# Own tokens' chunks first: a new order of the weights at the start of a two-layer trunk on four cores

## The chip, the cores and the metric

The kernel runs on one Trainium2 chip with 8 cores. The program is launched on all 8, but only the even ones work (`partition_id() % 2 < 1`): four cores, each with 64 of the 256 tokens. The time is that of the slowest core, in microseconds (us). There is no exchange between the cores; each reads all weights, 354.6 MB.

## The reference, cut to what matters

```python
proj = x @ w_in
z, xbc, dt, q, k, v, ga, gb = jnp.split(proj, IN_SPLITS, axis=-1)
xbc = jax.nn.silu(causal_depthwise_conv(xbc, conv_w, conv_b))
xs, bm, cm = jnp.split(xbc, ...)              # X, B and C
dt = jax.nn.softplus(dt + dt_bias)
y = ssd_chunked(xh, dt, a, bm, cm)            # C B^T, decayed, times X
y = (y + d_skip * xh) * silu(z), normed by groups
y_att = sliding_window_sink_attention(q, k, v, sinks)
merged = sigmoid(ga) * (y_ssd @ w_pa) + sigmoid(gb) * (y_att @ w_pb)
x  = layer_norm(alpha * x + merged @ w_o)
x  = layer_norm(alpha * x + swiglu(x))
```

All is float32, with D_MODEL 2048, 256 tokens, 8 state groups. A core computes the outputs of its own 64 tokens. For these it needs z, q, the gates and C of its own tokens only (C with the three tokens ahead, for the convolution), but dt, B and X of all 256 tokens of its window, and keys and values of 128.

## The kernel before, in words

The weights come as one stream of 343 chunks of 128 x 2048 float32 (1.05 MB; dt's is smaller, as are the last ones). They are read in the order in which TensorE uses them, mostly two chunks to a load of 2.10 MB, into `ring`, which holds ten chunks. A load begins when TensorE has freed its place (`begin_load`, line 476; `free` from `load_plan`). Loads 0 to 5 and then the even ones are issued by SP, the odd ones from 7 by GpSimd (POOL).

`schedule()` (line 122) writes one list of steps, and each engine walks that list and does its own part of every step, in that order. The kinds of chunks:

- *wide* chunks (own tokens, plain float32): 4 matmuls of 512 columns (the trace counts each of them twice and shows x8), line 589. They are numbered (w, k): q has w = 0 and 1, z follows. `lights(n)` puts n wide chunks into the list.
- *tall* chunks (g, f), six to a group g: f = 0 is B, f = 1 is C, f = 2 to 5 are X. B and X take all 256 tokens at the precision of a split: ScalarE rounds half of the chunk into `w_hi` (line 804), VectorE subtracts it and writes the rest into `w_lo` in place (line 1087), and TensorE multiplies both (lines 626 and 628, 16 matmuls of each kind). The step of this work is `tall_split`. C takes the own tokens only, plain float32, without a split (line 646, 16 matmuls, x32 in the trace).
- *dt* (into `y_ps`) and eight *kv* chunks (keys and values), both split too (`dt_split`, `kv_split`).

A tall chunk is followed by its `convolve` step: for B and X ScalarE copies the low half out of PSUM into `low` (line 821), VectorE adds it into `proj` (967); for C VectorE copies (964). Then VectorE does four taps (973, 980) and ScalarE SiLU (835), into `b_act`, `c_act` or `x_act`. The tall banks of PSUM alternate.

The order at the start: six wide chunks; `x_split` (the window `x_raw` of 256 tokens is split into `x_hl`, lines 794 and 1078); dt; kv 0 and one wide chunk, and so on to kv 7; then the groups. In a group each tall chunk is followed by two wide chunks or so (`LIGHTS`). The step sizes (`step_sizes`, lines 928 to 951, some 20 dependent small operations on VectorE) come in (0, 0), ahead of the split of (0, 2). Other small steps, such as scores, turns (transposes, line 548) and `y` (line 727), hang on places (g, f) in the table `extra`.

`x_own` holds the 67 tokens that the wide and C chunks use. VectorE copies it out of `x_raw` (line 1038), and TensorE's first wide chunk waits for that copy. SP first issues `pack` (constants and small parameters), then `x_raw` (2.10 MB), then load 0.

Of the kernel before, what the change touches and what calls it, by code (L numbers as in the profile page):

```python
# [10 lines left out]
ALU = mybir.AluOpType  # L11
AX = mybir.AxisListType

P = 128
# [3 lines left out]
SEQ = 256  # L18
# [6 lines left out]
SSD_HEADS = 64  # L25
# [52 lines left out]
PART_K = 2 * KT // PARTS  # L78
FIRST_LIGHTS = 6
LIGHTS = [13, 13, 13, 13, 12, 12, 11, 11]  # L80

# [35 lines left out]
def schedule():  # L117
# [23 lines left out]

    lights(FIRST_LIGHTS)
    add("x_split")
    add("dt_split")
# [37 lines left out]
    for g in range(SSD_GROUPS):  # L182
        for f in range(FEATS):
            add("tall", g, f, chunk=True)

            following = {0: (g, 2), 1: None, FEATS - 1: (g + 1, 0)}.get(f, (g, f + 1))
            if f and following and following[0] < SSD_GROUPS:
                add("tall_split", *following)
            add("convolve", g, f)
            for kind, details, turns in extra[g, f]:  # L190
                add(kind, *details, turns=turns)
            if f == 0:
                add("tall_split", *following)
            lights(LIGHTS[g] * (f + 1) // FEATS - LIGHTS[g] * f // FEATS)

# [50 lines left out]
def load_plan(chunk_steps):  # L246
# [5 lines left out]
    total = len(cols)  # L252
    lone = set(range(total - len(LAST_COLS) - 1, total))
    loads, held, chunk, at, begin = [], [], 0, 0, 0
# [22 lines left out]
def hybrid_trunk(nc, a, out):  # L277
# [6 lines left out]
    with ExitStack() as ctx:  # L284
# [181 lines left out]
        def wait_half_free(eng, index, m):  # L466
# [3 lines left out]
            elif index:  # L470
                wait_chunk(eng, split_chunks[index - 1][1])

        def hidden_round(r):
            return sum(HIDDEN_ROUNDS[:r]), HIDDEN_ROUNDS[r]
# [60 lines left out]
        def _(pe):  # L535
# [24 lines left out]
            def wide_chunk(c, w, k):  # L560
                last = k == WIDE_CHUNKS[w] - 1
                if w == W_Q and k == 0:
                    pe.wait_ge(x_own_ready, 1)
                if k == 0 and w >= 2 and w not in (W_O, W_O + 1, W_DOWN, W_DOWN + 1):
# [69 lines left out]
            def tall_chunk(c, g, f):  # L634
                n = FEATS * g + f
                if n < 2:
                    pe.wait_ge(kv_taken, n + 1)
                else:
                    pe.wait_ge(proj_taken, n - 1)
# [10 lines left out]
                split_products(bank, P, "tall", g, f)  # L650

            for kind, c, t, details in steps:
                if kind == "dt":
# [4 lines left out]
                elif kind == "dt_turn":  # L658
# [3 lines left out]
                    for m in range(2):  # L662
                        mm = pe.transpose(turn(t)[:, SSD_HEADS * m:SSD_HEADS * (m + 1)], proj[0:SSD_HEADS, P * m:P * (m + 1)],
                                          ident[0:SSD_HEADS, 0:SSD_HEADS])
                    mm.then_inc(turn_done, 1)
                elif kind == "kv":
                    for m in range(2):
                        k = 2 * details[0] + m
# [34 lines left out]
                elif kind == "scores_cb":  # L703
                    g = details[0]
                    pe.wait_ge(conv_act, FEATS * g + 2)
                    begin_turn(t)
                    for m in range(2):
                        mm = pe.matmul(turn(t)[:, OWN * m:OWN * m + OWN], b_act[:, g % 2, P * m:P * m + P], c_act[:, g % 2, :],
                                       start=True, stop=True)
                    mm.then_inc(turn_done, 1)  # L710
                elif kind == "x_turn":
                    g, f = details
                    pe.wait_ge(conv_act, FEATS * g + f + 3)
                    turn_tiles(t, [x_act[:, f % 2, P * m:P * m + P] for m in range(2)])
# [70 lines left out]
        def _(act):  # L785
# [4 lines left out]
            for kind, c, t, details in steps:  # L790
# [24 lines left out]
                elif kind == "convolve":  # L815

                    g, f = details
                    n = FEATS * g + f
                    if f != 1:
# [3 lines left out]
                    if f == 0:  # L823
                        dst = b_act[:, g % 2, :]
                    elif f == 1:
                        dst = c_act[:, g % 2, :]
                    else:
                        dst = x_act[:, f % 2, :]
                    if f < 2 and g >= 2:
                        wait_turn(act, turn_of["scores_cb", g - 2])  # L830
# [79 lines left out]
        def _(dve):  # L910
# [42 lines left out]
            def convolve(g, f):  # L953

                n = FEATS * g + f
                taps = [feat[:, F_CONV + CONV_TAPS * n + tap:F_CONV + CONV_TAPS * n + tap + 1] for tap in range(CONV_TAPS)]
                bias = feat[:, F_BIAS + n:F_BIAS + n + 1]
                if n:
                    dve.wait_ge(conv_done, n)
                else:  # L960
                    wait_turn(dve, turn_of["dt_turn",])
                if f == 1:
                    wait_chunk(dve, chunk_of["tall", g, f])
                    V.tensor_copy(proj[:, 0:REACH + OWN], tall_ps[:, n % 2, 0:REACH + OWN]).then_inc(proj_taken, 1)
# [71 lines left out]
            dve.wait_ge(consts_landed, 16)  # L1036
            dve.wait_ge(x_landed, 16)
            V.tensor_copy(x_own[:], x_raw[:].rearrange("p n k t -> p (n k) t")[:, :, SEQ - OWN - REACH:SEQ]).then_inc(x_own_ready, 1)
            for kind, c, t, details in steps:
                if kind == "dt_sum":  # L1040
                    dve.wait_ge(dt_low, 1)
                    V.tensor_tensor(proj[0:SSD_HEADS], y_ps[0:SSD_HEADS, 0:SEQ], low[0:SSD_HEADS, 0, :], ALU.add
                                    ).then_inc(dt_summed, 1)
# [254 lines left out]
```

## Time and profile before

| | us |
|---|---|
| median of three runs | 982.36 (976.63 to 983.52) |
| the profiled execution, whole | 975.63 |
| its span on the slowest core (core 4) | 973.9 |
| TensorE busy | 858.1 |
| VectorE busy | 328.4 |
| ScalarE busy | 233.0 |
| weights and inputs moved | 354.57 MB, mean 364 GB/s |

The span is the time between the first and the last instruction of the slowest core; 1.7 us of the execution lie around it. A row of the timeline gives start and length in us, the engine, the line of the kernel, output and inputs, shapes, the count of merged instructions, and in brackets the idle time of the engine ahead of it with what ended it. PE is TensorE, DVE VectorE, ACT ScalarE.

### The profile page before, as it was taken

The numbers are of one execution on the slowest core, as the hardware profiler recorded it, in microseconds if no ns is written. First come the engines' busy times: TensorE is split into PE (matmuls) and PEld (weight loads), VectorE is DVE, ScalarE is ACT, GpSimd is POOL, SyncE is SP. The second block draws the span as 40 slices with busy tenths as digits, with TensorE's granted clock in tenths as the row PEclk, the third lists the DMA queues.
The fourth block names the chain that finished last, engine by engine and source line by source line (L and its number), as shares of the span: only waits on it lengthen the run. The fifth ranks groups of instructions, "written<-read, shape, count | busy, mean of one in ns | idle before, by whom it ended". The sixth has DMA issues, their size and how long they took to land.

```text
span 973.9 us, 10642 instructions; the slowest of 8 cores (6.7 to 973.9 us)
## 1 busy us (share of the span) xinstructions
PE 858.1 (88%) x4520; PEld 451.9 (46%) x4520; DVE 328.4 (34%) x524; ACT 233.0 (24%) x332; POOL 46.4 (5%) x97
## 2 busy tenths in 40 slices
PE   3898999999999899999999998879777777777776
PEld 1455666665666576666666643322222222332222
DVE  2355645646647248555574621010000000000001
ACT  2344423534444325442342410001000000000000
POOL 1000000000000000000000000000000000000000
PEclk9999999999999979999999999979999999999998
DMA  8999798887797858888878899999999999999994
GB/s 359 424 428 413 286 340 343 329 333 294 306 366 282 324 192 332 307 341 313 321 296 335 332 397 430 426 404 426 429 427 428 430 427 427 427 428 429 427 428 179
DMA packets 25183, 354.57 MB, mean 364 GB/s; under 512 B 2800, under 2 KB 2800, under 8 KB 3504
## 3 DMA queue, kind: packets, MB, share of 16 engines
q1 hardware_dynamic: 13392, 186.38, 47.1%
q0 software_dynamic: 11744, 167.52, 42.9%
q8 instruction: 36, 0.59, 0.2%
q14 instruction: 11, 0.09, 0.0%
HBM read 353.36 MB, written 0.52 MB: 363 GB/s over the span
## 4 chain that ended last, share of the span: by engine, by line
PE 61%; DMA 33%; DVE 3%; issue 1%; ACT 1%; SPq 0%; DVEq 0%
DMA ring_sb<-weights 33%; PE wide_ps L589 28%; PE tall_ps L626 15%; PE tall_ps L628 7%; PE tall_ps L646 3%; PE turn_ps L548 1%; PE y_ps L727 1%; PE tall_ps L673 1%; PE tall_ps L674 1%; PE turn_ps L701 1%; PE tall_ps L675 1%; DVE w_lo_sb L1087 1%; ACT w_hi_sb L804 0%; PE turn_ps L745 0%; PE y_ps L626 0%
## 5 line engine op out<-in xcount | busy, mean ns | idle before, releaser
L626 PE MATMUL tall_ps<-x_hl_sb,w_hi_sb 128*128 128x512 f32 x640 | 232.8, 406 | 4.1 <-DVE w_lo_sb L1087 3.9
L589 PE MATMUL wide_ps<-ring_sb,x_t_sb 128*64 128x512 f32 (+1 forms) x768 | 163.2, 569 | 43.8 <-DMA ring_sb<-weights 41.9
L628 PE MATMUL tall_ps<-x_hl_sb,w_lo_sb 128*128 128x256 f32 x640 | 180.3, 282 | 0.0
L1087 DVE TENSOR_TENSOR w_lo_sb<-ring_sb,w_hi_sb 128x1024 fp32r<-128x1024 f32 (+1 forms) x98 | 117.6, 1214 | 178.0 <-ACT w_hi_sb L804 177.5
L589 PE MATMUL wide_ps<-ring_sb,x_own_sb 128*64 128x512 f32 x640 | 148.7, 606 | 18.0 <-DMA ring_sb<-weights 18.0
L626 PEld LDWEIGHTS tall_ps<-x_hl_sb,w_hi_sb 128*128 128x128 f32 x640 | 121.0, 189 | 64.1 <-issue 35.3
L804 ACT ACTIVATE w_hi_sb<-ring_sb 128x1024 fp32r<-128x1024 f32 (+1 forms) x98 | 100.9, 1047 | 117.0 <-PE tall_ps L628 63.2
L589 PEld LDWEIGHTS wide_ps<-ring_sb,x_t_sb 128*64 128x64 f32 x768 | 52.0, 138 | 151.2 <-DMA ring_sb<-weights 73.9
L628 PEld LDWEIGHTS tall_ps<-x_hl_sb,w_lo_sb 128*128 128x128 f32 x640 | 121.6, 190 | 0.0
L589 PE MATMUL wide_ps<-ring_sb,hidden_t_sb 128*64 128x512 f32 (+2 forms) x368 | 81.7, 592 | 22.4 <-DMA ring_sb<-weights 22.4
L589 PEld LDWEIGHTS wide_ps<-ring_sb,x_own_sb 128*64 128x64 f32 x640 | 42.9, 138 | 98.9 <-issue 94.3
L481 POOL DMA_DIRECT2D ring_sb<-weights x82 | 43.5, 530 | 899.4 <-PE wide_ps L589 674.0
L1162 DVE TENSOR_TENSOR hidden_sb<-gate_h_sb,wide_ps 128x512 f32<-128x512 f32 (+1 forms) x6 | 3.9, 642 | 207.3 <-PE wide_ps L589 207.3
L980 DVE SCALAR_TENSOR_TENSOR conv_sb<-proj_sb,pack_sb,conv_sb 128x255 f32<-128x255 f32 (+1 forms) x144 | 64.8, 450 | 5.1
L589 PE MATMUL wide_ps<-ring_sb,y_t_sb 128*64 128x512 f32 x256 | 59.6, 611 | 4.7 <-DMA ring_sb<-weights 4.0
L589 PEld LDWEIGHTS wide_ps<-ring_sb,hidden_t_sb 128*64 128x64 f32 x368 | 25.3, 140 | 78.3 <-issue 41.6
L1014 DVE BATCH_NORM_STATS2 quad_tuples_sb<-wide_ps 128x6 f32<-128x512 f32 x4 | 2.8, 698 | 143.3 <-PE wide_ps L589 143.3
L646 PEld LDWEIGHTS tall_ps<-x_own_sb,ring_sb 128*128 128x128 f32 x256 | 32.4, 209 | 9.8 <-issue 9.8
L646 PE MATMUL tall_ps<-x_own_sb,ring_sb 128*128 128x67 f32 x256 | 33.6, 295 | 3.3 <-DMA ring_sb<-weights 3.3
L589 PE MATMUL wide_ps<-ring_sb,merged_t_sb 128*64 128x512 f32 x128 | 31.0, 617 | 6.0 <-DMA ring_sb<-weights 5.3
L589 PEld LDWEIGHTS wide_ps<-ring_sb,y_t_sb 128*64 128x64 f32 x256 | 17.6, 139 | 39.2 <-issue 32.3
L887 ACT ACTIVATE hidden_t_sb<-turn_ps 128x512 f32<-128x512 f32 (+1 forms) x6 | 3.4, 561 | 131.4 <-PE turn_ps L548 131.4
(165 smaller groups left out, 520.9 us busy)
## 6 DMA issues: line engine op xcount, KB each, us to landing
ring_sb<-weights SPq DMA_DIRECT2D x85, 2048.0 KB, 17.9
ring_sb<-weights POOLq DMA_DIRECT2D x79, 2048.0 KB, 16.3
x_raw_sb<-x_win SPq DMA_DIRECT2D x1, 2048.0 KB, 8.3
ln_par_sb<-ln_rows SPq DMA_DIRECT2D x1, 2048.0 KB, 17.3
ring_sb<-weights SPq DMA_DIRECT2D x1, 1600.0 KB, 25.0
ring_sb<-weights SPq DMA_DIRECT2D x1, 1024.0 KB, 19.3
ring_sb<-weights POOLq DMA_DIRECT2D x1, 1024.0 KB, 17.7
ring_sb<-weights POOLq DMA_DIRECT2D x1, 512.0 KB, 13.7
```

Of the source, the lines that this page charges most:

```text
L481: eng.dma_start(ring[:, at:at + width], src).then_inc(landing(n), 16)
L548: mm = pe.transpose(turn(t)[:, P * n:P * n + P], tile, ident[:])
L589: mm = pe.matmul(wide(w)[OWN * j:OWN * j + OWN, first:first + n], stationary(w, PER * k + i), weights[:, at:at + n], start=k == 0 and i == ...
L626: pe.matmul(bank, hi[:, cols], x.rearrange("p o t -> p (o t)"), start=m == 0 and k == 0, stop=False, skip_group_check=True)
L628: mm = pe.matmul(bank[:, 0:SEQ], lo[:, cols], x[:, 0, :], start=False, stop=m == 1 and k == KT // 2 - 1, skip_group_check=True)
L646: mm = pe.matmul(bank[:, 0:REACH + OWN], weights[:, P * k:P * k + P], x_own[:, k, :], start=k == 0, stop=k == KT - 1)
L673: pe.matmul(tall_ps[:, n, :], x[:, 0, :], hi[:, cols], start=k == 0, stop=False)
L674: pe.matmul(tall_ps[:, n, :], x[:, 0, :], lo[:, cols], start=False, stop=False)
L675: mm = pe.matmul(tall_ps[:, n, :], x[:, 1, :], hi[:, cols], start=False, stop=k == KT - 1)
L804: A(w_hi[:, m, 0:cols.stop - cols.start], weights[:, cols], ACT.Copy).then_inc(hi_done, 1)
L980: ins = V.scalar_tensor_tensor(acc, u, taps[tap], acc, ALU.mult, ALU.add)
L1087: V.tensor_tensor(lo_of(chunk_of[chunk])[:, cols], weights[:, cols], w_hi[:, m, 0:n].bitcast(F32), ALU.subtract).then_inc(lo_done, 1)
```

## The change

The order of the steps at the start is new. One wide chunk, then eight times one wide chunk and one C chunk, with their convolutions; the split of the 256 tokens stands behind the fourth C chunk. Behind them come dt, the keys and the groups as before, but the groups have no C chunk any more: (g, 1) is a place with small steps and wide chunks only. `LIGHTS` goes from 98 to 95 wide chunks over the groups (9 instead of 6 come ahead of dt), and each group now has two behind each place, the last group one behind (7, 0).

`x_own` gets an input and a DMA of its own (0.55 MB), the first that SP issues. Load 0 holds only chunk 0; the pack goes behind it, the window behind load 2. `c_act` has a place for each group. The counts of finished convolutions go by a new table `conv_index`, since C's come first. dt's sum goes to a tile `dt_proj` of its own. TensorE waits, ahead of the first kv chunk, until all eight C chunks have been copied out of PSUM.

```diff
-FIRST_LIGHTS = 6
-LIGHTS = [13, 13, 13, 13, 12, 12, 11, 11]
+LIGHTS = [12, 12, 12, 12, 12, 12, 12, 11]
...
-    lights(FIRST_LIGHTS)
-    add("x_split")
+    lights(1)
+    for g in range(SSD_GROUPS):
+        lights(1)
+        add("tall", g, 1, chunk=True)
+        add("convolve", g, 1)
+        if g == SSD_GROUPS // 2 - 1:
+            add("x_split")
     add("dt_split")
     add("dt", chunk=True)
     add("kv_split", 0)
...
-            add("tall", g, f, chunk=True)
-
             following = {0: (g, 2), 1: None, FEATS - 1: (g + 1, 0)}.get(f, (g, f + 1))
+            if f != 1:
+                add("tall", g, f, chunk=True)
             if f and following and following[0] < SSD_GROUPS:
                 add("tall_split", *following)
-            add("convolve", g, f)
+            if f != 1:
+                add("convolve", g, f)
...
-    lone = set(range(total - len(LAST_COLS) - 1, total))
+    lone = {0} | set(range(total - len(LAST_COLS) - 1, total))
...
-        c_act = sbuf("c_act", 2, OWN)
+        c_act = sbuf("c_act", SSD_GROUPS, OWN)
...
-            sp_eng.dma_start(pack[:], a["pack"]).then_inc(consts_landed, 16)
-            sp_eng.dma_start(x_raw[:].rearrange("p n k t -> p (n k t)"), a["x_win"]).then_inc(x_landed, 16)
+            sp_eng.dma_start(x_own[:].rearrange("p k t -> p (k t)"), a["x_own"]).then_inc(x_own_ready, 16)
...
                 if not by_pool(n):
                     begin_load(sp_eng, n)
+                if n == 0:
+                    sp_eng.dma_start(pack[:], a["pack"]).then_inc(consts_landed, 16)
+                if n == 2:
+                    sp_eng.dma_start(x_raw[:].rearrange("p n k t -> p (n k t)"), a["x_win"]).then_inc(x_landed, 16)
...
                 elif kind == "kv":
+                    if details[0] == 0:
+                        pe.wait_ge(proj_taken, SSD_GROUPS)
```

The order on TensorE at the start, before (589 are wide chunks, x4 for each; 626 and 628 begin dt):

```order
L589 MATMUL wide_ps<-ring_sb,x_own_sb 64x512 x24
L626 MATMUL y_ps<-x_hl_sb,w_hi_sb 128x512
L628 MATMUL y_ps<-x_hl_sb,w_lo_sb 128x256
```

And after, where the last C chunk (655, once 646) stands directly ahead of dt (635):

```order
L598 MATMUL wide_ps<-ring_sb,x_own_sb 64x512 x8
L655 MATMUL tall_ps<-x_own_sb,ring_sb 128x67 x16
L598 MATMUL wide_ps<-ring_sb,x_own_sb 64x512 x4
...
L598 MATMUL wide_ps<-ring_sb,x_own_sb 64x512 x4
L655 MATMUL tall_ps<-x_own_sb,ring_sb 128x67 x16
L635 MATMUL y_ps<-x_hl_sb,w_hi_sb 128x512
L637 MATMUL y_ps<-x_hl_sb,w_lo_sb 128x256
```

Eight C chunks with their wide chunks have moved ahead of dt.

VectorE ahead of dt's split, after (975, 984 and 991 are one C chunk's convolution, 1096 the split):

```order
L975 COPY proj_sb<-tall_ps 128x67
L984 TENSOR_SCALAR conv_sb<-proj_sb,pack_sb 128x64
L991 SCALAR_TENSOR_TENSOR conv_sb<-proj_sb,pack_sb,conv_sb 128x64 x3
L1096 TENSOR_TENSOR w_lo_sb<-ring_sb,w_hi_sb 128x576 x2
```

Before, the split of the tokens stood there:

```order
L1038 COPY x_own_sb<-x_raw_sb 128x1072
L1078 TENSOR_TENSOR x_hl_sb<-x_raw_sb,x_hl_sb 128x8x256 x2
L1087 TENSOR_TENSOR w_lo_sb<-ring_sb,w_hi_sb 128x576 x2
```

So dt's split now comes behind a convolution.

TensorE between (0, 0) and (0, 2), before:

```order
L589 MATMUL wide_ps<-ring_sb,x_own_sb 64x512 x8
L646 MATMUL tall_ps<-x_own_sb,ring_sb 128x67 x16
L589 MATMUL wide_ps<-ring_sb,x_own_sb 64x512 x8
```

And after:

```order
L598 MATMUL wide_ps<-ring_sb,x_own_sb 64x512 x16
```

The C chunk is gone from between the wide chunks; the same holds in each group.

## Rows read from the trace of the kernel before

**Rows 1.** Span and mean granted clock of each core.

```profile
core 4: 973.9 us, clock 0.978
```

**Rows 2.** Busy time by stretch, core 4; last: clock, DMA share, GB/s.

```profile
core 4: us, PE busy (x) PEld busy (x) DVE busy (x) ACT busy (x) POOL busy (x), PEclk, DMA share, GB/s
16.00:80.00 64.00, 59.27 (x251) 31.53 (x252) 25.24 (x22) 22.04 (x24) 2.82 (x5) 1.00 1.01 427
150.00:550.00 400.00, 394.22 (x2279) 258.40 (x2276) 230.55 (x376) 162.78 (x237) 15.84 (x30) 0.99 0.82 313
550.00:590.00 40.00, 39.05 (x246) 18.92 (x245) 12.07 (x21) 6.24 (x12) 2.11 (x4) 1.00 0.96 387
700.00:750.00 50.00, 37.90 (x168) 10.92 (x164) 0.69 (x1) 1.79 (x3) 2.63 (x5) 1.00 1.00 427
```

**Rows 3.** What TensorE waited for in the whole span, core 4.

```profile
PE wide_ps L589 <- DMA ring_sb<-weights: 91.7, 58, 16.3
```

**Rows 4.** Timeline of the start.

```profile
6.38 0.26 ACT L789 ACTIVATE exp_alog_sb<-pack_sb 128x64 f32<-128x64 f32 x1 [2.66 <-DMA pack_sb<-pack]
...
11.27 3.71 ACT L794 ACTIVATE x_hl_sb<-x_raw_sb 128x2048 fp32r<-128x2048 f32 x2 [4.64 <-DMA x_raw_sb<-x_win]
...
16.29 9.18 PE L589 MATMUL wide_ps<-ring_sb,x_own_sb 128*64 128x512 f32 x32 [16.29 <-DMA ring_sb<-weights]
...
25.98 3.65 PE L589 MATMUL wide_ps<-ring_sb,x_own_sb 128*64 128x512 f32 x16 [0.51 <-DMA ring_sb<-weights]
...
29.81 1.26 ACT L804 ACTIVATE w_hi_sb<-ring_sb 128x576 fp32r<-128x576 f32 x2 [14.82 <-DMA ring_sb<-weights]
...
31.43 0.47 PE L626 MATMUL y_ps<-x_hl_sb,w_hi_sb 128*128 128x512 f32 x1 [1.79 <-DVE w_lo_sb L1087]
```

**Rows 5.** Timeline between (0, 0) and (0, 2).

```profile
84.91 3.65 PE L589 MATMUL wide_ps<-ring_sb,x_own_sb 128*64 128x512 f32 x16
...
88.50 3.79 PE L646 MATMUL tall_ps<-x_own_sb,ring_sb 128*128 128x67 f32 x32
...
92.22 3.65 PE L589 MATMUL wide_ps<-ring_sb,x_own_sb 128*64 128x512 f32 x16
...
96.32 2.35 DVE L1087 TENSOR_TENSOR w_lo_sb<-ring_sb,w_hi_sb 128x1024 fp32r<-128x1024 f32 x2
...
97.68 0.47 PE L626 MATMUL tall_ps<-x_hl_sb,w_hi_sb 128*128 128x512 f32 x1 [1.81 <-DVE w_lo_sb L1087]
```

**Rows 6.** Timeline behind the C chunk of group 4.

```profile
342.13 7.06 PE L646 MATMUL tall_ps<-x_own_sb,ring_sb 128*128 128x67 f32 x32 [3.32 <-DMA ring_sb<-weights]
...
349.30 0.23 DVE L964 COPY proj_sb<-tall_ps 128x67 f32<-128x67 f32 x1 [1.41 <-PE tall_ps L646]
...
349.92 0.93 DVE L980 SCALAR_TENSOR_TENSOR conv_sb<-proj_sb,pack_sb,conv_sb 128x64 f32<-128x64 f32 x3
...
350.94 0.26 ACT L835 ACTIVATE c_act_sb<-conv_sb 128x64 f32<-128x64 f32 x1 [4.49 <-DVE conv_sb L980]
```

**Rows 7.** Timeline between (g, 0) and C, groups 1 and 4.

```profile
147.30 1.04 PE L548 MATMUL turn_ps<-ident_sb,q_sb_sb 128*128 128x128 f32 x8
...
152.68 2.00 ACT L804 ACTIVATE w_hi_sb<-ring_sb 128x1024 fp32r<-128x1024 f32 x2 [0.78 <-DMA ring_sb<-weights]
...
153.77 2.36 DVE L1087 TENSOR_TENSOR w_lo_sb<-ring_sb,w_hi_sb 128x1024 fp32r<-128x1024 f32 x2 [3.57 <-ACT w_hi_sb L804]
...
337.15 1.28 ACT L835 ACT_TABLE_LOAD   x1 [2.61 <-DVE conv_sb L980]
...
338.45 0.42 ACT L835 ACTIVATE b_act_sb<-conv_sb 128x256 f32<-128x256 f32 x1
```

**Rows 8.** Busy time by stretch and clock, core 4.

```profile
99.00:102.00 3.00, 3.00 (x11) 2.57 (x10) 2.22 (x6) 0.26 (x1) 0.00 (x0) 0.51 0.98 404
342.00:349.00 7.00, 6.87 (x32) 6.90 (x32) 2.36 (x2) 2.00 (x2) 0.00 (x0) 0.50 0.62 253
```

**Rows 9.** Timeline of core 2.

```profile
144.34 0.77 PE L626 MATMUL tall_ps<-x_hl_sb,w_hi_sb 128*128 128x512 f32 x1 [4.66 <-DVE w_lo_sb L1087]
```

More of the change, by code:

```diff
@@ L342, in hybrid_trunk @@
         cb = sbuf("cb", 2, OWN)
+        dt_proj = sbuf("dt_proj", SEQ)
         low = sbuf("low", 2, SEQ)
@@ L471, in wait_half_free @@
                 wait_chunk(eng, split_chunks[index - 1][1])
+        conv_index = {details: n for n, details in enumerate(s[3] for s in steps if s[0] == "convolve")}
         def hidden_round(r):
@@ L561, in wide_chunk @@
                 last = k == WIDE_CHUNKS[w] - 1
-                if w == W_Q and k == 0:
-                    pe.wait_ge(x_own_ready, 1)
                 if k == 0 and w >= 2 and w not in (W_O, W_O + 1, W_DOWN, W_DOWN + 1):
@@ L634, in tall_chunk @@
             def tall_chunk(c, g, f):
[L635 to L638, printed above, removed]
+                n = conv_index[g, f]
+                if n in (SSD_GROUPS, SSD_GROUPS + 1):
+                    pe.wait_ge(kv_taken, n - SSD_GROUPS + 1)
+                elif n > 1:
                     pe.wait_ge(proj_taken, n - 1)
@@ L650, in tall_chunk @@
                 split_products(bank, P, "tall", g, f)
+            pe.wait_ge(x_own_ready, 16)
             for kind, c, t, details in steps:
@@ L662, in _ @@
                     for m in range(2):
-                        mm = pe.transpose(turn(t)[:, SSD_HEADS * m:SSD_HEADS * (m + 1)], proj[0:SSD_HEADS, P * m:P * (m + 1)],
+                        mm = pe.transpose(turn(t)[:, SSD_HEADS * m:SSD_HEADS * (m + 1)], dt_proj[0:SSD_HEADS, P * m:P * (m + 1)],
                                           ident[0:SSD_HEADS, 0:SSD_HEADS])
@@ L704, in _ @@
                     g = details[0]
-                    pe.wait_ge(conv_act, FEATS * g + 2)
+                    pe.wait_ge(conv_act, conv_index[g, 0] + 1)
                     begin_turn(t)
                     for m in range(2):
-                        mm = pe.matmul(turn(t)[:, OWN * m:OWN * m + OWN], b_act[:, g % 2, P * m:P * m + P], c_act[:, g % 2, :],
+                        mm = pe.matmul(turn(t)[:, OWN * m:OWN * m + OWN], b_act[:, g % 2, P * m:P * m + P], c_act[:, g, :],
                                        start=True, stop=True)
@@ L712, in _ @@
                     g, f = details
-                    pe.wait_ge(conv_act, FEATS * g + f + 3)
+                    pe.wait_ge(conv_act, conv_index[g, f + 2] + 1)
                     turn_tiles(t, [x_act[:, f % 2, P * m:P * m + P] for m in range(2)])
@@ L817, in _ @@
                     g, f = details
-                    n = FEATS * g + f
+                    n = conv_index[g, f]
                     if f != 1:
@@ L825, in _ @@
                     elif f == 1:
-                        dst = c_act[:, g % 2, :]
+                        dst = c_act[:, g, :]
                     else:
                         dst = x_act[:, f % 2, :]
-                    if f < 2 and g >= 2:
+                    if f == 0 and g >= 2:
                         wait_turn(act, turn_of["scores_cb", g - 2])
@@ L1041, in _ @@
                     dve.wait_ge(dt_low, 1)
-                    V.tensor_tensor(proj[0:SSD_HEADS], y_ps[0:SSD_HEADS, 0:SEQ], low[0:SSD_HEADS, 0, :], ALU.add
+                    V.tensor_tensor(dt_proj[0:SSD_HEADS], y_ps[0:SSD_HEADS, 0:SEQ], low[0:SSD_HEADS, 0, :], ALU.add
                                     ).then_inc(dt_summed, 1)
@@ L1285 @@
             "x_win": window.reshape(P, -1),
+            "x_own": np.ascontiguousarray(window[:, :, SEQ - OWN - REACH:]).reshape(P, -1),
             "pack": np.concatenate([constants(core), feat, np.repeat(sinks, OWN, axis=0)] + vectors + [keys], axis=1),
```

7 lines of the change are left out of this document (2 added, 5 removed).

## The prediction

> **What bounds the kernel now.** I read the table of cores first, then the busy times by stretch, then what TensorE waited for, and last the timeline of the first 30 us and of the places that the edit touches. Only four cores work, and the slowest sets the time: core 4 with 973.9 us [rows 1]. The stretches show two regimes [rows 2]. From 16 to 80 us the DMA runs at 427 GB/s, all it has. From 150 to 550 us TensorE is busy for 394.2 of 400 us while the DMA moves 313 GB/s: there the weights are ahead, the ring is full, and a load is issued when TensorE frees its place. From about 550 us the DMA is again at full rate (387, then 427 GB/s) and TensorE is busy for only 37.9 of 50 us. TensorE's long total wait for weights (91.7 us, [rows 3]) is mostly of this last part. So the end is the moment at which TensorE has worked through the mixer, plus a tail at the rate of the DMA. A microsecond lost or won by TensorE before 550 us moves the end by one: the ring is full then, and the loads of the tail are issued by what TensorE frees.
>
> In the first 550 us TensorE loses little: the start (first matmul at 16.29 us), 0.51 and 1.79 us of waits before 32 us [rows 4], 1.81 us at 97.68 [rows 5], and some stalls later. So the most that any reordering of the same matmuls can give is the start.
>
> **The start.** Loads land one after another at a steady rate: the pack can be used at 6.38 us, the window at 11.27, the first pair of chunks at 16.29 [rows 4]. The window is 128 x 4096 x 4 B = 2.10 MB, and 4.89 us for it is 429 GB/s; I use 427, so 2.10 MB is 4.9 us and one chunk (1.05 MB) is 2.46. Ahead of the first matmul stand now 0.44 + 2.10 + 2.10 = 4.64 MB, after the change x_own's 0.55 and one chunk's 1.05 = 1.60 MB. That is 3.04 MB or 7.1 us less: TensorE starts at 9.2 us. The copy on VectorE goes too (it was hidden behind the first load). The pack, now behind chunk 0, lands at 10.2, and what needs it first is the first C chunk's convolution after 20 us.
>
> The next loads come in this order: the pack and load 1 (2.55 MB, landed at 15.1), load 2 (20.0), the window (24.9), load 3 (29.8), and then one each 4.9 us. A wide chunk takes 3.65 / 2 = 1.8 us, a C chunk 3.7 (88.50 to 92.22) [rows 5]. So TensorE finishes chunk 0 at about 12.8 (at the low clock 3.7 us), waits 2.3 us for load 1, takes 5.5 us for each pair of a wide and a C chunk at the high clock, and arrives before load 3: five of the seven microseconds are waited away again, and it starts load 3 at 29.8. From there a pair costs it 5.5 us against 4.9 of the DMA, and it never waits for a landing again. Six pairs (loads 3 to 8) end at 29.8 + 33.0 = 62.8 us. The window, moved on SP's queue past three loads of the ring, is wanted by the split of the tokens (3.71 us of ScalarE, [rows 4]) only behind the fourth C chunk at about 40.8 us, 16 us after it lands; the C chunks' convolutions that wait behind this split have 5.5 us each and need 2, so it costs nothing.
>
> **The hand-over to dt.** Behind the eighth C chunk comes dt, and nothing lies between them on TensorE. But ScalarE's and VectorE's orders have that C chunk's convolution ahead of dt's split. In the trace the chain behind a C chunk is: end at 349.19, VectorE's copy at 349.30, the taps until 350.85, SiLU at 350.94 for 0.26 [rows 6]. Then the split of half of dt, 29.81 to 31.43 = 1.62 us [rows 4]. Together 2.0 + 1.6 = 3.65 us with TensorE idle, so dt starts at 66.45. The new wait of the keys for the C chunks' copies out of PSUM ends long before, since dt's 5.6 us lie between.
>
> Where would it start with nothing won or lost? Now dt starts at 31.43 with 6 wide chunks behind it; after the change 9 wide and 8 C chunks are behind it: 31.43 + 3 x 1.8 + 8 x 3.7 = 66.4. So all that the early start gives is gone when dt begins: 0.0 us.
>
> **dt to the first X chunk.** The eight keys' chunks alternate with wide chunks as now (TensorE is busy there 59.3 of 64 us, [rows 2], the missing part being its waits before 32 us and small ones). Between tall chunk (0, 0) and (0, 2) stand now two wide, C, two wide chunks. The split of (0, 2) waits on VectorE for the convolution of (0, 0) and for the whole chain of step sizes: it is done at 97.55, and TensorE starts at 97.68, 12.77 us after it finished (0, 0) at 84.91 [rows 5]. Now 10.96 us of work cover this and 1.81 are idle. After the change the C chunk is gone and four wide chunks (7.3 us) cover it: 5.5 us idle, **+3.7**. The work was paid earlier, the chain hasn't become shorter.
>
> **The other groups.** Here too only four wide chunks and the small turns stand between (g, 0) and (g, 2), while ScalarE's and VectorE's orders hold the convolution, the turns' copies and then the split. From the end of (1, 0) at 147.1 to the end of the first half's split (153.77 + 1.18 = 154.95) it is 7.9 us, with 0.78 of it waited for [rows 7]. The cover will be 1.2 (turns) + 7.3 + 0.8 (scores) = 9.3 there. Later groups add a table load of 1.28 (337.15, SiLU at 338.45, [rows 7]) and lose ScalarE's copies of q: chain about 8.1, cover 8.6 to 11. They just hold. The last group has one wide chunk fewer ahead (11 for it): cover 0.4 + 5.5 against 6.2 to 7.5, **+1.0** (0.3 to 1.6). For the other six I take 0.5 in all, between 0 and 6 (1 us each if the chain is as long as the longest and the cover the shortest).
>
> What a table load costs decides here. The row has 1.28 us, and SiLU begins 1.30 us after the load did. The Trainium skill (ScalarE: Activation LUTs, "What ACT_TABLE_LOAD costs") counts a drain with each switch, 2.66 us in all; by that, an estimate of the page, the chain would be 9.4 us and two or three groups would idle some 0.8 us each, 2 us more in the sum. The row shows the engine at work again without such a drain, so I go by the row.
>
> **The clock.** An idle TensorE loses its clock: after the 1.81 us it stood at 0.51 from 99 to 102 us, 1.2 instead of 2.4 GHz [rows 8], some 1.6 us lost. After the 3.3 us stall at 342.13 the whole C chunk ran at 0.50 and took 7.06 instead of 3.7 us, 3.3 lost and more behind it, say 5 [rows 6, 8]. The new order has these idle stretches: before load 1 and load 3 (partly absorbed by the wait for load 3; 0 to 3.5, I take 1.5), before dt (1.6 to 5, take 1.7) and 5.5 instead of 1.8 us before (0, 2) (0 to 3.4 more, take 1.0). **+4.2**.
>
> **What may come back.** On core 2 TensorE was idle for 4.66 us until 144.34, waiting for a split [rows 9]; I take it that the chunk landed late. With slow C chunks first the weights get ahead by two to three loads before the keys begin, which makes such late landings rarer: -1 (0 to -8 on a core that had it; core 4, the slowest, had none there). The stalls at 325 and 342 on core 4 came with the ring long filled, and I see nothing in the edit that touches them.
>
> **Sum** against the profiled execution of 975.63 us (span 973.9): 0.0 + 3.7 + 1.0 + 0.5 + 4.2 - 1.0 = +8.4, so 984.0. The median of the runs, 982.36, is 6.7 us above that execution; with the same 8.4 it gives 990.8. I say **990**. A measurement of this kernel tells about 1%, 9.8 us, from no change, so this lies just inside it.
>
> **Rivals.**
> *The C chunks hold the clock down* (1002, +20). At the low clock a C chunk did not bring it back: the whole of 342 to 349 stayed at 0.50 though TensorE was busy for 6.87 of 7 us [rows 8]. The new order has eight of them in turn with single wide chunks just when the engine starts cold and with gaps. Each pair at half rate costs 5.5 us; two to three pairs more make +11 to +17 over the forecast, of which load 3's wait absorbs a part, hence +12. It decides from the second pair behind load 3 that still runs at half rate. Against it: the first four wide chunks take 9.18 us now where 7.3 would do at the full clock [rows 4], so only about one of them ran at half rate; wide chunks do bring it back. The Trainium skill (TensorE: Matmul & The Clock Gate, "What's actually happening") has a busy engine released to its full clock; by that rule the first pair would be enough and this rival would be dead, but the row at 342 shows an engine busy and not released.
> *The hand-over in all groups is short* (1002, +20 too). If ScalarE's copies and table load push the split behind the cover in six groups, each costs 1 us and often 1.7 of clock: +6 to +16 over the forecast, +12 as the middle.
> *It is faster* (975). The early start survives: if the C chunks' convolution doesn't hold up dt (3.65 gone) and the better lead takes the late landings away on the slowest core (the 5 us and the 5 us of clock of core 4 at 325 to 352 included), the sum is 8.4 - 3.65 - 1.7 - 10 = -7. It decides from a start of dt before 63 us. For it speaks that core 4's stalls are DMA's; against, that the order of ScalarE is fixed and shows the convolution ahead.
> *The edit does nothing*: TensorE's work is the same and the tail hides all (982). Against: the ring is full at 550 us.
>
> **Numbers.** Forecast 0.60 (its own range 984 to 997), clock 0.13, groups 0.12, faster 0.10, nothing 0.05. Range 977 to 1002. Faster by over 1% (below 972.5) 0.04; within 1% 0.49: a little over half of the forecast's share (0.34), most of "faster" (0.06), "nothing" (0.05), 0.04 of the two bad rivals; slower by over 1% 0.47: 0.26 of the forecast and 0.21 of the two bad rivals.
>
> **What would show it.** First matmul at 9 us; load 3's first matmul at 29.8; a wait of some 3.6 us before the first y_ps matmul at about 66 to 69 us; a wait of 5.5 us between (0, 0) and (0, 2), which ends at about 130 to 135; no C chunk behind it; a wait of 1 us in the last group; the tail as now. If dt starts before 65 us, or the wait before (0, 2) is below 4 us, I am wrong in the sum; if the granted clock in 30 to 60 us is far below 1, the first rival has it.

## The result: 1.2% slower, and the profile after

The changed kernel takes 994.43 us (median of 20 runs, 984.66 to 999.46), the kernel before 983.52 (970.32 to 990.25, 20 runs): ratio 1.012, 95% interval 1.0093 to 1.0148. The forecast was 990. Executions in which the cores of one die run longer at a lower clock, or that lie over 1.5% above the fastest of their kernel, are left out of the ratios and their intervals, while medians in us and the median cores below include them (without them a median core moves by 0.9 us at most). The profiled execution took 995.66 us. First the table of cores of the changed kernel, then the busy times of core 6 by stretch (last: granted clock, DMA share, GB/s) and its wait for weights:

```profile
core 0: 978.2 us, clock 0.976
...
core 2: 977.8 us, clock 0.987
...
core 4: 981.3 us, clock 0.975
...
core 6: 993.9 us, clock 0.972
```

```profile
16.00:80.00 64.00, 58.65 (x349) 44.49 (x347) 18.22 (x45) 8.63 (x15) 2.31 (x4) 0.84 0.95 401
80.00:150.00 70.00, 56.52 (x236) 30.92 (x236) 34.17 (x50) 23.58 (x27) 2.65 (x5) 0.92 0.82 317
150.00:550.00 400.00, 390.44 (x2190) 249.17 (x2189) 234.33 (x361) 169.53 (x243) 15.89 (x30) 0.99 0.81 307
```

```profile
PE wide_ps L598 <- DMA ring_sb<-weights: 95.3, 65, 8.5
```

Core 6 is 12 us behind the other three. Its first stretch ran at a mean clock of 0.84 where the view has 1.00 for core 4 before [rows 2] (somewhat less in truth, see below). The total wait for weights is hardly changed (95.3 against 91.7 us, [rows 3]), but these totals hold the wait for the first chunk, 8.5 and 16.3 us. Behind it the waits rose from 75.4 to 86.8 us. The timeline of its TensorE at the start, then all engines where dt begins, then TensorE around the split of (0, 2), then a late split in group 4 (ScalarE and TensorE), and TensorE in the last group and behind the mixer:

```profile
8.51 3.68 PE L598 MATMUL wide_ps<-ring_sb,x_own_sb 128*64 128x512 f32 x8 [8.51 <-DMA ring_sb<-weights]
14.50 2.37 PE L598 MATMUL wide_ps<-ring_sb,x_own_sb 128*64 128x512 f32 x8 [2.31 <-DMA ring_sb<-weights]
16.79 7.10 PE L655 MATMUL tall_ps<-x_own_sb,ring_sb 128*128 128x67 f32 x32
...
30.52 1.94 PE L598 MATMUL wide_ps<-ring_sb,x_own_sb 128*64 128x512 f32 x8
...
49.25 2.98 PE L598 MATMUL wide_ps<-ring_sb,x_own_sb 128*64 128x512 f32 x8 [1.91 <-DMA ring_sb<-weights]
...
67.81 0.23 DVE L975 COPY proj_sb<-tall_ps 128x67 f32<-128x67 f32 x1 [4.05 <-PE tall_ps L655]
...
69.39 0.26 ACT L847 ACTIVATE c_act_sb<-conv_sb 128x64 f32<-128x64 f32 x1 [5.33 <-DVE conv_sb L991]
69.55 1.24 ACT L816 ACTIVATE w_hi_sb<-ring_sb 128x576 fp32r<-128x576 f32 x2
70.25 1.43 DVE L1096 TENSOR_TENSOR w_lo_sb<-ring_sb,w_hi_sb 128x576 fp32r<-128x576 f32 x2 [0.90 <-ACT w_hi_sb L816]
...
71.16 0.77 PE L635 MATMUL y_ps<-x_hl_sb,w_hi_sb 128*128 128x512 f32 x1 [3.45 <-DVE w_lo_sb L1096]
...
114.23 3.68 PE L598 MATMUL wide_ps<-ring_sb,x_own_sb 128*64 128x512 f32 x8 [5.83 <-DMA ring_sb<-weights]
...
135.13 7.09 PE L598 MATMUL wide_ps<-ring_sb,x_own_sb 128*64 128x512 f32 x32
147.74 0.77 PE L635 MATMUL tall_ps<-x_hl_sb,w_hi_sb 128*128 128x512 f32 x1 [5.52 <-DVE w_lo_sb L1096]
...
381.39 2.00 ACT L816 ACTIVATE w_hi_sb<-ring_sb 128x1024 fp32r<-128x1024 f32 x2 [11.05 <-DMA ring_sb<-weights]
...
383.85 0.76 PE L635 MATMUL tall_ps<-x_hl_sb,w_hi_sb 128*128 128x512 f32 x1 [7.03 <-DVE w_lo_sb L1096]
...
547.70 0.47 PE L635 MATMUL tall_ps<-x_hl_sb,w_hi_sb 128*128 128x512 f32 x1 [0.56 <-DVE w_lo_sb L1096]
...
604.78 3.65 PE L598 MATMUL wide_ps<-ring_sb,y_t_sb 128*64 128x512 f32 x16 [0.78 <-DVE y_t_sb L1144]
```

The reader sees the early start (8.51 against 16.29, [rows 4]) waited away, two new waits at the places named (3.45 before dt, 5.52 before (0, 2)), and the lower clock: the C chunk at 16.79 took 7.10 us where one takes 3.8, and the first matmul behind each new wait 0.77 where 0.47 would do. From dt to (0, 2) core 6 took 76.6 us. Before it was 66.2 [rows 4, 5]; without the C chunk between (0, 0) and (0, 2) 62.5 would do. The 14.1 more are 3.7 of added wait, 5.83 of a late landing at 114.23, and 4.6 of half clock and small waits. Together with dt's start, 4.8 us later than an even exchange (71.16 against 66.4), that is 18.9 of the 20.0 us between the spans [rows 1]; behind (0, 2) each of the two cores had late landings of its own (7.03 us at 383.85 here, 3.32 at 342.13 before [rows 6]). The tail hasn't changed: 389.1 us from the matmul at 604.78 to the end, and 389.4 before, from this row of core 4:

```profile
584.46 5.37 PE L589 MATMUL wide_ps<-ring_sb,y_t_sb 128*64 128x512 f32 x24 [0.78 <-DVE y_t_sb L1135]
```

One row of core 6 is easily passed over: 1.91 us at 49.25, a wait for load 6, behind which the wide chunk took 2.98 us (1.94 at the full clock) and the C chunk 4.37 (3.79).

How long the clock can stay down is best seen on core 2, though its span is the shortest of the four. Timeline of its TensorE, changed kernel:

```profile
14.53 3.68 PE L598 MATMUL wide_ps<-ring_sb,x_own_sb 128*64 128x512 f32 x8 [2.23 <-DMA ring_sb<-weights]
18.14 7.10 PE L655 MATMUL tall_ps<-x_own_sb,ring_sb 128*128 128x67 f32 x32
25.17 3.68 PE L598 MATMUL wide_ps<-ring_sb,x_own_sb 128*64 128x512 f32 x8
28.78 7.10 PE L655 MATMUL tall_ps<-x_own_sb,ring_sb 128*128 128x67 f32 x32
35.81 3.68 PE L598 MATMUL wide_ps<-ring_sb,x_own_sb 128*64 128x512 f32 x8
39.42 4.35 PE L655 MATMUL tall_ps<-x_own_sb,ring_sb 128*128 128x67 f32 x32
```

Every pair lasts 10.6 us instead of 5.6 until 40 us, without a gap. The view of stretches prints clock 1.00 for 16 to 26 us here: it knows only recorded changes, and this core's first is at 40.6. Ahead of the first change, durations tell the clock. So this core's mean of 0.987 is too high, and so is the 1.00 of core 4 before, whose first four wide chunks took 9.18 us instead of 7.3 [rows 4].

### The profile page after: what moved, and what is told of

Same layout as the page of the kernel before. It is cut to its first block, busy times and chain, and to the rows that moved or that the text cites. A ratio compares the mean times of both kernels' runs of the same rounds, so it can differ in the third digit from the quotient of the medians.

```text
span 993.9 us, 10633 instructions; the slowest of 8 cores (6.8 to 993.9 us)
## 1 busy us (share of the span) xinstructions
PE 864.5 (87%) x4520; PEld 459.2 (46%) x4520; DVE 327.8 (33%) x523; ACT 232.6 (23%) x332; POOL 46.6 (5%) x97
## 4 chain that ended last, share of the span: by engine, by line
PE 54%; DMA 37%; DVE 4%; ACT 2%; issue 2%; SPq 0%; DVEq 0%; ACTq 0%
DMA ring_sb<-weights 37%; PE wide_ps L598 25%; PE tall_ps L635 15%; PE tall_ps L637 7%; PE tall_ps L655 2%; PE turn_ps L559 1%; DVE w_lo_sb L1096 1%; ACT w_hi_sb L816 1%; PE turn_ps L713 1%; DVE conv_sb L991 1%; PE y_ps L635 1%; PE y_ps L739 1%; PE tall_ps L685 0%; PE turn_ps L757 0%; PE tall_ps L687 0%
## 5 line engine op out<-in xcount | busy, mean ns | idle before, releaser
L598 PE MATMUL wide_ps<-ring_sb,x_own_sb 128*64 128x512 f32 x640 | 153.8, 620 | 18.6 <-DMA ring_sb<-weights 18.5
L598 PEld LDWEIGHTS wide_ps<-ring_sb,x_t_sb 128*64 128x64 f32 x768 | 55.7, 139 | 146.9 <-issue 97.5
L598 PEld LDWEIGHTS wide_ps<-ring_sb,hidden_t_sb 128*64 128x64 f32 x368 | 25.6, 136 | 77.9 <-issue 49.3
```

The source lines that it names most:

```text
L598: mm = pe.matmul(wide(w)[OWN * j:OWN * j + OWN, first:first + n], stationary(w, PER * k + i), weights[:, at:at + n], start=k == 0 and i == ...
```

## The experiments

"Median core" is the median over the spans of all four working cores in all timed runs of a kernel. It is needed because on a chip the slowest core is mostly the same one. Where a median core of the kernel before is given, it is from the same chip. Chance moves it: drawing the runs anew from those measured (an estimate) gives a difference of two median cores an interval of some 2 to 4 us either way.

**1. The change again.** No edit.

> The changed kernel once more, beside the next three, so that they are compared on one chip, and for the spans of each core. Theory (the early start is waited away before dt, and the C chunks are missing as cover before (0, 2)): ratio to the kernel before 1.012 again, first matmul at 8.5 to 9.1 us, dt's first matmul at 69 to 75 us against 66.4 that would be even, a wait of 5.5 us before (0, 2). Rival (one slow core alone makes it slower): cores 0, 2 and 4 would stand where they stand in the kernel before and only core 6 some 10 us above; by the theory all four stand 5 to 10 us above.

988.52 us, ratio 1.0052 (1.0011 to 1.0093). Medians of cores 0, 2, 4, 6: 979.6, 977.8, 977.8, 986.4; of the kernel before on this chip 968.3, 964.1, 970.3, 982.3. Median core 980.0 against 969.3. So all cores lose, by 11.3, 13.7, 7.5 and 4.1 us, and the one that was slowest before loses least: the ratio of the metric understates the change on this chip. The expected ratio of 1.012 did not come; that all four cores lose did, so it is not one slow core alone. The waits stand as in the profile after (3.45 before dt, 5.51 to 5.53 before (0, 2), on all cores).

**2. Two wide chunks ahead of dt** instead of between the last C chunks.

```diff
     for g in range(SSD_GROUPS):
-        lights(1)
+        if g < 6:
+            lights(1)
...
+    lights(2)
     add("dt_split")
```

> The wide chunks ahead of C chunks 6 and 7 stand behind them instead, so two wide chunks (3.6 us) cover the hand-over to dt. Theory: the wait of 3.4 us before dt's first matmul goes (0.3 us or less is left), and with it the clock at half rate behind it: 4 to 6 us faster than the changed kernel (989 to 991 where that has 994). Rival (the DMA or the clock decides, not this chain): the time is given back at the keys, and the end moves by less than 1 us.

986.36 us, ratio 1.0014 (0.9975 to 1.0054), median core 976.3: 3.7 us less than the change (estimated interval 0.8 to 6.9). Core 0's timeline, TensorE:

```profile
62.48 2.75 PE L600 MATMUL wide_ps<-ring_sb,x_own_sb 128*64 128x512 f32 x12
65.67 0.47 PE L637 MATMUL y_ps<-x_hl_sb,w_hi_sb 128*128 128x512 f32 x1 [0.44 <-DVE w_lo_sb L1098]
```

Of the 3.45 us 0.44 is left, and the first matmul takes 0.47, so the clock held too. Core 2 is the exception: behind a wait of 3.92 us for a landing at 50.5 it ran 30.7 us at half clock.

**3. Cover over the step sizes**: one more wide chunk behind each of three late places, five behind (0, 0).

```diff
-            lights(LIGHTS[g] * (f + 1) // FEATS - LIGHTS[g] * f // FEATS)
+            lights({(0, 0): 5, (3, 5): 1, (5, 5): 1, (6, 5): 1, (7, 5): 1}.get((g, f), 2))
```

> Three wide chunks more stand between (0, 0) and (0, 2), and (7, 0) has its second one; four places (g, 5) have one instead of two. Theory: the wait of 5.5 us before (0, 2) goes, with 6.8 us at half clock behind it, and the 0.6 us in the last group: 6 to 9 us faster than the changed kernel. Rival (the early wide chunks only eat the lead of the weights, and a late landing takes the place of the wait): 0 to 3 us faster, with new waits on the ring between 100 and 160 us.

983.69 us, ratio 0.9996 (0.9971 to 1.0021), median core 971.4: 8.6 us less than the change (estimated interval 4.9 to 12.0). Timeline of core 6:

```profile
133.77 12.24 PE L598 MATMUL wide_ps<-ring_sb,x_own_sb 128*64 128x512 f32 x56
146.38 0.47 PE L635 MATMUL tall_ps<-x_hl_sb,w_hi_sb 128*128 128x512 f32 x1 [0.37 <-DVE w_lo_sb L1096]
```

5.52 has become 0.37 here and the clock is full behind it (0.47). Two small waits are new on all cores, of 1.66 us at 416 to 429 and 1.43 at 566 to 578; the change's waits of some 0.57 us in (4, 0), at (4, 5) and in the last group are gone.

**4. The early start alone**: the kernel before with x_own's own load and the new order of the first loads, C chunks in the groups.

```diff
+            sp_eng.dma_start(x_own[:].rearrange("p k t -> p (k t)"), a["x_own"]).then_inc(x_own_ready, 16)
...
+                if n == 0:
+                    sp_eng.dma_start(pack[:], a["pack"]).then_inc(consts_landed, 16)
+                if n == 2:
+                    sp_eng.dma_start(x_raw[:].rearrange("p n k t -> p (n k t)"), a["x_win"]).then_inc(x_landed, 16)
```

> The kernel before with the early own tokens alone: x_own by its own DMA, load 0 with one chunk, the pack and the window behind loads 0 and 2, the order of the steps as before. Theory: the early start alone gives nothing, since dt needs the window's split, which now starts at 24.9 instead of 11.3 us: first matmul at 9, dt at 32.5 to 33.5 instead of 31.4, time 0 to +4 us against the kernel before. Rival (an earlier first matmul is an earlier end): -7 us.

990.11 us over all six runs, but 984.41 over the three that the ratio counts: 0.9966 (0.9878 to 1.0054). Median core 970.5 against 969.3. TensorE of core 0 starts at 8.92 and loses it again:

```profile
14.80 3.65 PE L590 MATMUL wide_ps<-ring_sb,x_own_sb 128*64 128x512 f32 x16 [2.20 <-DMA ring_sb<-weights]
19.69 3.65 PE L590 MATMUL wide_ps<-ring_sb,x_own_sb 128*64 128x512 f32 x16 [1.24 <-DMA ring_sb<-weights]
28.43 3.68 PE L590 MATMUL wide_ps<-ring_sb,x_own_sb 128*64 128x512 f32 x8 [5.09 <-DMA ring_sb<-weights]
32.80 0.77 PE L627 MATMUL y_ps<-x_hl_sb,w_hi_sb 128*128 128x512 f32 x1 [0.68 <-DVE w_lo_sb L1087]
```

dt begins at 32.80 instead of 31.43 [rows 4]. The expected -7 us of an early start did not come: without weights behind it, it is worth nothing that these runs can tell.

**5. Both covers** (edits of 2 and 3), twice, on two chips.

> Both covers at once: two wide chunks behind the last C chunk, ahead of dt, and seven instead of four between (0, 0) and (0, 2). Theory (the two waits and the clock behind them add up): the median span over the four cores was 980.0 us with the changed kernel, 976.3 and 971.4 with one cover each, 969.3 with the kernel before, so 967 to 969 now, 0.998 to 1.000 of the kernel before. Rival (the gains overlap, or the early start is worth its 7 us once the waits are gone): 971, or 962.

> The kernel with both covers again, beside the one with the late start, so that the two are compared on one chip. It had a ratio of 0.996 to the kernel before; 0.992 to 1.000 again, its first matmul at 8.8 us and dt at 65.4 to 65.8 us, or up to 5 us later on a core whose clock stays down at the start.

977.81 us, ratio 0.9962 (0.9913 to 1.0012), and 981.16 us, ratio 1.0014 (0.9977 to 1.005); median core 969.6 against 970.0 before, and 969.3 against 971.0. The 10.7 us that the change had cost are gone, and hardly more: 0.4 and 1.7 us under the kernel before are within chance. dt begins at 65.4 to 65.8 us on all cores in the first, 65.9 to 71.8 in the second. Late landings are there on three of the four cores of the first (2.99, 5.06 and 7.10 us between 103 and 112 us). Core 6 of the first:

```profile
103.50 3.68 PE L600 MATMUL wide_ps<-ring_sb,x_own_sb 128*64 128x512 f32 x8 [7.10 <-DMA ring_sb<-weights]
```

**6. Three wide chunks first**, then C chunks, four of them with a wide chunk behind; both covers.

```diff
-    lights(1)
+    lights(3)
     for g in range(SSD_GROUPS):
-        lights(1)
...
+        if g < 4:
+            lights(1)
+    lights(2)
```

> As the kernel with both covers, but with three wide chunks ahead of the first C chunk, the last four C chunks in a row. Theory on the clock (at half rate a C chunk doesn't bring it back, wide chunks do): the clock is up before the first C chunk on all cores, by 25 us at the latest, where some cores stood at half rate until 41 us; dt starts at 66 to 68 us on all cores instead of 69 to 75; 1 to 4 us faster than with both covers in the median core. Rival (it is chance, whichever chunks run): first clock rise spread between 11 and 41 us as before.

978.94 us, ratio 0.9948 (0.9911 to 0.9986), median core 969.3, the same as with both covers (969.6). The expectation held in its first step and missed in the rest: the clock was up by 20.3 us on all cores, ahead of the first C chunk, but fell again with the wait before load 3, and dt began at 67.9 to 74.4 us instead of 66 to 68. Core 4:

```profile
29.41 6.11 PE L657 MATMUL tall_ps<-x_own_sb,ring_sb 128*128 128x67 f32 x32 [2.70 <-DMA ring_sb<-weights]
35.45 3.68 PE L600 MATMUL wide_ps<-ring_sb,x_own_sb 128*64 128x512 f32 x8
39.06 7.10 PE L657 MATMUL tall_ps<-x_own_sb,ring_sb 128*128 128x67 f32 x32
46.09 3.68 PE L600 MATMUL wide_ps<-ring_sb,x_own_sb 128*64 128x512 f32 x8
```

**7. All C chunks in a row**: one wide chunk, eight C, eight wide; covers as in 5.

> As the kernel with both covers, but one wide chunk, then all eight C chunks in a row, then eight wide chunks. Theory on the clock: none of the C chunks brings it back, so they run at half rate, 7.1 us each, from 15 to 72 us, and the clock rises only in the wide chunks behind them; dt starts at about 88 us and the kernel is some 20 us slower than with both covers. Rival (any busy TensorE gets its clock back): up within the first two C chunks, 3.7 us for each after that, dt at 66 to 70 us, the same time as with both covers within 3 us.

1001.95 us (4 runs), ratio 1.0153 (1.0069 to 1.0237), median core 991.3: 22 us over both covers. Timeline and stretches of core 0:

```profile
14.72 53.91 PE L657 MATMUL tall_ps<-x_own_sb,ring_sb 128*128 128x67 f32 x256 [2.19 <-DMA ring_sb<-weights]
68.56 11.83 PE L600 MATMUL wide_ps<-ring_sb,x_own_sb 128*64 128x512 f32 x42
```

```profile
15.80:73.80 58.00, 58.00 (x263) 54.18 (x264) 15.58 (x42) 5.65 (x10) 1.24 (x2) 0.50 0.66 262
73.80:80.00 6.20, 6.20 (x32) 2.10 (x30) 0.00 (x0) 0.00 (x0) 0.53 (x1) 1.00 1.00 417
```

TensorE was busy for 58.00 of 58 us at 0.50, the 1.2 GHz level: until 68.56 with C chunks, 52.8 us of them, and then for 5.2 us with wide chunks. The clock rose only when wide chunks ran, on this core at 73.8. C chunks in a row do not bring it back; they keep it where it is full (10.93 us for three of them in experiment 10). The Trainium skill (TensorE: Matmul & The Clock Gate, "What's actually happening") has a busy engine come up to full clock; by that the row would read 1.00 for nearly all of it and the eight C chunks would have taken some 30 us (eight times 3.7, an estimate). The measurement decides, and it differs from the rule.

**8. The kernel before with one more wide chunk** between (0, 1) and (0, 2), one fewer behind (0, 5).

```diff
-            lights(LIGHTS[g] * (f + 1) // FEATS - LIGHTS[g] * f // FEATS)
+            lights(LIGHTS[g] * (f + 1) // FEATS - LIGHTS[g] * f // FEATS + {(0, 1): 1, (0, 5): -1}.get((g, f), 0))
```

> The kernel before with one more wide chunk between (0, 0) and (0, 2), taken from behind (0, 5). Theory: its wait of 1.8 us before (0, 2) and the half clock behind it (3.4 us of it on some cores) go: 2 to 3.5 us faster than the kernel before in the median core. Rival: nothing, since only the slowest core counts and that one waits for late landings: within 1 us.

987.52 us, ratio 1.0048 (1.0014 to 1.0082), median core 974.4 against 970.0: a miss. Cores 0 and 2 now waited 5.9 to 6.1 us for a landing near 100 us:

```profile
100.85 6.38 PE L589 MATMUL wide_ps<-ring_sb,x_own_sb 128*64 128x512 f32 x16 [6.12 <-DMA ring_sb<-weights]
```

Core 4 had no wait of over 0.5 us between 80 and 250 us, so there the cover did what it was to do, and its median fell from 965.5 to 963.1 while the other three rose. Why the late landings came isn't settled; a rival that nothing here excludes is that wide chunks used earlier take the lead of the weights.

**9. The late start in the new order**: both covers, but pack and window first, x_own copied from the window as before, load 0 with two chunks.

```diff
-            sp_eng.dma_start(x_own[:].rearrange("p k t -> p (k t)"), a["x_own"]).then_inc(x_own_ready, 16)
+            sp_eng.dma_start(pack[:], a["pack"]).then_inc(consts_landed, 16)
+            sp_eng.dma_start(x_raw[:].rearrange("p n k t -> p (n k t)"), a["x_win"]).then_inc(x_landed, 16)
```

> The kernel with both covers, but with the start of the kernel before: the pack and the window first, then load 0 with two chunks, own tokens copied out of the window by VectorE. Theory (the early start is waited away for loads 1 and 3, and its gaps cost clock): first matmul at 16.3 us instead of 8.8, no wait of over 1.5 us between it and dt, dt at 65 to 67 us as with the early start (65.4 to 65.8), and the end within 3 us of it, rather earlier. Rival (the early start is worth its 7 us in this order): dt at 72 us, 6 to 7 us slower than with both covers.

992.24 us (6 runs), ratio 1.0141 (1.0076 to 1.0206), median core 980.7: a miss of 11 us. dt began at 67.5 on core 6 alone, at 77.1 to 79.4 on the others. Core 0:

```profile
53.05 20.71 PE L654 MATMUL tall_ps<-x_own_sb,ring_sb 128*128 128x67 f32 x96 [2.14 <-DMA ring_sb<-weights]
```

Behind a wait of 2 us just ahead of them, three C chunks ran at half clock nearly throughout. The views of DMA issues (KB each, median us from issue to landing) of core 0, first 28 to 29 us, then 34 to 35, show why it waited:

```profile
ring_sb<-weights SPq DMA_DIRECT2D x1, 2048.0 KB, 24.3
...
ring_sb<-weights POOLq DMA_DIRECT2D x1, 2048.0 KB, 14.8
```

SP's load issued between 28 and 29 us landed at about 53, GpSimd's of 34.48 at 49.3: the younger load came first. The Trainium skill (DMA: Bandwidth & Descriptors, "Queues, rings and completion order") has each DMA engine go round between the queues that it has work for. Two queues then share the engines, and a load alone in its queue can pass one that stands behind others; these two rows agree.

**10. SP alone issues the first twelve loads**, in kernel 9 and in kernel 5.

```diff
-ALONE = 6
+ALONE = 12
```

> The kernel of e9_late_start with one number changed: SP alone issues the first twelve loads, where GpSimd issued loads 7, 9 and 11. In e9 three of four cores waited 2.1 to 2.3 us at 52.8 us for a landing, behind which the clock stood at half for 20 to 24 us and dt began at 77 to 79 us. Theory A: GpSimd's load 7, issued at 34.5 us while SP still had loads queued (28 us from issue to landing), took a share of the DMA engines from SP's older ones and landed out of order; then without it loads land in order, the wait at 52.8 us is 0 to 1 us, dt begins at 65 to 69 us on all four cores, and the median core is 8 to 11 us below e9's 980.7, so 970 to 973. Rival B: with the pack and the window first the C chunks simply catch up with the loads; then the wait at about 52.8 us stays at 2 us, dt stays at 77 to 79 us, and the median core at 979 to 982.

> The kernel of e5_both and e10_both_again with the same number changed: SP alone issues the first twelve loads. In e10 dt began at 69.3, 65.9, 66.2 and 71.8 us on cores 0, 2, 4 and 6, and core 6, the slowest, waited for a late landing at 100 to 120 us. Theory A (GpSimd's loads overtake SP's older ones at the start, nothing more): dt at 65.4 to 69 us, the median core within 2 us of 969.5, the late landings at 100 to 120 us as before, since they come with later loads; ratio 0.995 to 1.002. Rival (the shared queueing also makes those later ones): the waits above 2 us at 100 to 120 us are gone on the slowest core, and it is 3 to 6 us faster, ratio 0.990 to 0.995.

In kernel 9: 984.85 us, ratio 1.004 (1.0004 to 1.0075), median core 975.1 against 970.1 before, 5.6 less than 980.7. Core 0:

```profile
50.04 10.93 PE L654 MATMUL tall_ps<-x_own_sb,ring_sb 128*128 128x67 f32 x96
60.91 3.65 PE L597 MATMUL wide_ps<-ring_sb,x_own_sb 128*64 128x512 f32 x16
65.16 0.47 PE L634 MATMUL y_ps<-x_hl_sb,w_hi_sb 128*128 128x512 f32 x1 [0.60 <-DVE w_lo_sb L1097]
```

The wait is gone and the same three chunks take 10.93 instead of 20.71 us; dt begins at 64.7 to 65.7 on all four cores. So GpSimd's load beside SP's was the cause of that wait. The median core stayed 2 us above what was expected, since three cores now waited 4.35, 9.63 and 16.46 us for a split at 97 to 108 us (in experiment 9 core 6 waited 16.22 us at 110). In kernel 5: 979.79 us, ratio 0.9969 (0.9935 to 1.0004), median core 969.5: as the theory had it but for dt on core 2 (71.4 us), and the late landings stay (core 4, the slowest, waits 8.79 us until 108.67, core 0 has none). The rival, that GpSimd's share of the first loads makes those as well, falls.

## Why the prediction was right, by its steps

**What held.** The start (9.2 said; 8.5 to 9.1 measured), the wait for load 1 (2.3; 2.2 to 2.3), load 3's first matmul (29.8; 30.5 to 30.8 on three cores), the hand-over (3.65; 3.45), the wait before (0, 2) (5.5; 5.52 on every core), the unchanged tail. Giving each its cover back showed them as causes: experiment 2 took 3.0 us of idle time away and returned 3.7 on the median core, experiment 3 took 5.1 and returned 8.6. Half clock behind each wait went with it: dt's own matmuls took 1.3 to 2.7 us more in the change than before (1.7 said), and those behind (0, 2) lost 1.8 to 2.8 (from there to the next turn it was 7.4 to 8.4 us, and 5.63 at the full clock in experiment 3). Within chance that accounts for both. With both covers the median core is back where the kernel before has it.

**Worth of the early start.** Up to dt it is 0.0, as said: experiment 4 has it alone (+1.2, within chance), and in the new order the late start reached dt at the same 65 us once the loads landed in order (experiment 10). Behind dt the late start was 5.6 us slower (975.1 against 969.5), in waits near 100 us. Why is not known, so 0.0 is shown for the start of dt and not for the end.

**What was mis-sized.** The metric rose by 10.9 us where the sum had +8.4; on one chip the median core rose by 10.7. The term that was too small is the clock at the start, 1.5 of the +4.2: dt began at 69.3, 75.1, 69.1 and 71.2 us (cores 0, 2, 4, 6) instead of 66.45, so that part cost 2.7 to 8.7 us. The first rival, C chunks holding the clock down, thus was right as a mechanism: core 2 ran at half until 40 us, and experiment 7 shows it by itself. Its price of +20 came only where they stood in a row (991.3 against 970.0); with wide chunks between them the clock came back sooner or later. The 1.0 behind (0, 2) was about right: 1.8 to 2.8 lost on the four cores, against 0 to 1.6 before. The last group cost 0.56 instead of 1.0. The other groups had 0.60 and 0.18 us at 370 and 490 us on core 6 (0.5 said), but there TensorE waited for ScalarE's copy of a turn and not for the split; 0.58 at 417 stands at (4, 5), where no term was.

**What was wrong.** Two steps. First, "it never waits for a landing again" behind load 3: core 6, the slowest, waited 1.91 us for load 6 at 49.25, and with the clock behind it this made 3.5 of the 4.7 us by which its dt was late against 66.45. SP had issued that load between 30 and 31 us and it took 18.6 us to land; GpSimd's next one, issued at 36.49, took 14.8. The same load was waited for on core 2 in experiments 2 (3.92) and 3 (2.00). That GpSimd's load beside it is the cause is shown for experiment 9's order alone. Second, the step "come back, -1": slow C chunks first were to give the weights a lead and make late landings rarer. They came on one core or more in every order (2.36, 2.76 and 5.83 us between 107 and 119 us on three cores of the change, 7.10 and 8.79 in experiments 5 and 10), and neither the covers nor SP's queue moved them. In the trace of the kernel before only core 2 had one of over 2 us between 85 and 150 us (4.66 at 144.34, [rows 9]); one trace of each is too little to say that they became more frequent.

That 990 came within 4.4 us of 994.43 is in part luck: the clock at the start cost 2.7 to 8.7 us instead of 1.5, the late landings did not become rarer, and on the chip of experiment 1 the same change moved the metric by 4.5 us only.

**What stays open.** What makes a load land late. It happened most often between 95 and 137 us, but also later (7.03 us at 383.85 on core 6, in experiment 1 8.41 at 464.66 on core 0). Between 95 and 137 us it was neither the order of TensorE's chunks alone nor GpSimd's share of the first twelve loads; nothing else was tried.

## What to carry to other kernels

Work moved ahead of a dependent chain leaves the chain bare: count what stands between the chain's two ends after the move, and leave enough independent work there (here three wide chunks more over the step sizes and two ahead of dt took the loss back). An early first matmul is worth only what the loads behind it can follow. Behind a wait put work that brings the clock back, and not a row of C-like chunks (experiment 7 lost 22 us so); a finer order of the two kinds gained nothing (experiment 6).

## What the runs showed of the hardware

- C chunks (matmuls of 67 tokens) kept TensorE busy for 52.8 us, from 15.8 to 68.6, at 0.50 of its clock; it rose 5.2 us after wide chunks began. The same kind ran 11 us at 1.00 when it found the clock there (experiment 10).
- The length of a wait alone did not decide whether the clock fell: behind 1.91 us it did (core 6 of the change at 49.25, the wide chunk then took 2.98 us), behind 2.76 us it did not (core 4 at 107.67, a wide chunk in 1.94).
- On each chip one core is slower than the others: medians of the kernel before were 968.3, 964.1, 970.3, 982.3 on one, 980.7, 970.1, 965.5, 969.1 on another, 965.2, 969.9, 981.2, 970.3 on a third. A change that cost the four cores 11.3, 13.7, 7.5 and 4.1 us moved the metric by 4.5 us (experiment 1).
- With older loads in SP's queue, a load in GpSimd's queue, issued at least 5.4 us later, landed 3 to 4 us earlier (experiment 9).
